# Another SBUF phase for the split-off high halves of the weights and for the expert coefficients

### What is the reference?

```python
proj = h @ w_in                          # 1024 x 7696, twice; 1024 x 9232 once
x = x + gt1 * ((g_dn * y_dn + g_sb * y_sb) @ w_out)
f = (silu(h @ w1) * (h @ w3)) @ w2       # dense layer, 1024 x 3584
...
q = hn @ w_query                         # peer: scores, top 16 of 128 x 128 pairs
act = gelu(einsum('bld,blhkd->blhk', hb, expert_down[ib]))
coef = gate * act
out = einsum('blhk,blhkd->bld', coef, expert_up[ib])
```

### Which lines change?

The program does the same instructions on the same tiles. `WEIGHTS_AT` goes from 192 to 64, so all high halves that use it begin at 64 modulo 256 (projections, branches, dense SwiGLU, third layer's projections, peer queries, and the expert rows of both peer stages); the low halves and the raw weights stay at 192, the activations at 128. The coefficients of the last stage go from 192 to 128. The address of the branches' high tile is written without the modulo, which for 64 gives the same form as before.

```diff
-WEIGHTS_AT, BLOCKS_AT, REST_AT = 192, 128, 192
+WEIGHTS_AT, BLOCKS_AT, REST_AT = 64, 128, 192
...
-        high = alias("weights_high", k.proj_at - (BLOCKS_AT - WEIGHTS_AT) % 256, [P, H, SLOT])
+        high = alias("weights_high", k.proj_at - BLOCKS_AT + WEIGHTS_AT, [P, H, SLOT])
...
-        self.coef_high = units("peer_coef_high", PEER_RAW + PEER_HIGH, 1, F32R, [P, 4, T])
-        self.coef_low = units("peer_coef_low", PEER_RAW + PEER_HIGH + 1, 1, F32R, [P, 4, T])
+        self.coef_high = units("peer_coef_high", PEER_RAW + PEER_HIGH, 1, F32R, [P, 4, T], (BLOCKS_AT - REST_AT) % 256)
+        self.coef_low = units("peer_coef_low", PEER_RAW + PEER_HIGH + 1, 1, F32R, [P, 4, T], (BLOCKS_AT - REST_AT) % 256)
```

### Where does the old version spend its time?

How to read it: one execution, slowest core, us unless ns; L and a number is a source line. 1 busy time by engine, 2 the same in 40 slices (tenths; PEclk the granted TensorE clock), 3 DMA queues, 4 the chain that set the end, 5 groups by cost and what they waited for, 6 DMA issues and landing times. The chain is left out here.

```text
span 3576.8 us, 54182 instructions
## 1 busy us (share of the span) xinstructions
PE 3323.9 (93%) x21481; PEld 2989.6 (84%) x21481; DVE 2520.4 (70%) x3069; ACT 1918.8 (54%) x2116; POOL 107.1 (3%) x56
## 2 busy tenths in 40 slices
PE   5989899899887899999999998997788999999999
PEld 5989899899887688888888887995688999968887
DVE  7866566487754788888888986644664887685665
ACT  3545444263653577767777764643533445554554
POOL 1000000010000011011101100000000000000000
PEclk9999999999997999999999999998999999999999
DMA  7730365458022699999999984551043555405554
GB/s 267 271 129 25 126 241 218 168 187 287 6 95 94 248 367 366 366 363 369 362 367 363 370 323 163 188 176 42 24 157 121 187 184 185 132 1 186 192 192 158
DMA packets 291524, 739.27 MB, mean 207 GB/s; under 512 B 12817, under 2 KB 12818, under 8 KB 285586
## 3 DMA queue, kind: packets, MB, share of 16 engines
q1 hardware_dynamic: 291346, 736.85, 57.8%
HBM read 735.75 MB, written 1.05 MB: 206 GB/s over the span
## 5 line engine op out<-in xcount | busy, mean ns | idle before, releaser
L2233 DVE TENSOR_TENSOR weight_ring_low<-weight_ring,weights_high 128x2048 fp32r<-128x2048 f32 x224 | 508.4, 2311 | 100.4 <-ACT weights_high L2170 99.6
L2170 ACT ACTIVATE weights_high<-weight_ring 128x2048 fp32r<-128x2048 f32 x224 | 415.8, 1908 | 3.0 <-DMA weight_ring<-in_moe_w 3.0
L2098 PE MATMUL psum_all<-weight_ring_low,expert_in_turn_high 128*128 128x512 f32 x896 | 350.8, 392 | 0.0
L3378 PE MATMUL psum_all<-peer_h_high,expert_rows_high 128*128 128x256 f32 x1024 | 287.8, 281 | 5.1 <-DVE expert_rows_low L3426 5.1
L3378 PE MATMUL psum_all<-peer_h_low,expert_rows_high 128*128 128x256 f32 x1024 | 287.4, 281 | 0.0
L3378 PE MATMUL psum_all<-peer_h_high,expert_rows_low 128*128 128x256 f32 x1024 | 287.4, 281 | 0.0
L477 PE MATMUL psum_all<-h_high_projections,high_projections 128*128 128x256 f32 x960 | 273.0, 284 | 13.2 <-DVE h_low_projections L342 10.3
L477 PE MATMUL psum_all<-h_low_projections,high_projections 128*128 128x256 f32 x960 | 270.5, 282 | 0.0
L477 PE MATMUL psum_all<-h_high_projections,weight_ring_low 128*128 128x256 f32 x960 | 270.4, 282 | 0.0
L2233 DVE TENSOR_TENSOR weight_ring_low<-weight_ring,first_weights_high 128x2048 fp32r<-128x2048 f32 x112 | 257.6, 2340 | 2.4 <-issue 2.4
L3400 ACT ACTIVATE expert_rows_high<-expert_rows 128x1024 fp32r<-128x1024 f32 x128 | 135.5, 1060 | 183.6 <-PE psum_all L3378 181.6
(11 more groups left out here) (660 smaller groups left out, 9313.1 us busy)
## 6 DMA issues: line engine op xcount, KB each, us to landing
weight_ring<-in_moe_w SPq DMA_DIRECT2D x336, 1024.0 KB, 5.3
weight_ring<-in_w_in SPq DMA_DIRECT2D x48, 2048.0 KB, 8.5
expert_rows<-in_peer_down SPq DMA_DIRECT2D x128, 512.0 KB, 3.2
expert_rows<-in_peer_up SPq DMA_DIRECT2D x128, 512.0 KB, 3.2
weight_ring<-in_ffn_halves SPq DMA_DIRECT2D x42, 1024.0 KB, 6.1
branch_out<-in_ada_w SPq DMA_DIRECT2D x64, 512.0 KB, 9.9
weight_ring<-in_w_out SPq DMA_DIRECT2D x6, 2048.0 KB, 8.9
weight_ring<-in_ada_w SPq DMA_DIRECT2D x4, 2048.0 KB, 14.1
```

The source lines that it names most:

```text
L2098: mm = pe.matmul(k.ps[:, q, :], x[:, c], w[:, c], start=(c == 0 and n == 0), stop=(c == KC - 1 and n == 2))
L2170: act.activation(high[q][:, h * HALF:(h + 1) * HALF], k.ring[:, q, h * HALF:(h + 1) * HALF], ACT.Copy).then_inc(high_made[q], 1)
L2233: dve.tensor_tensor(k.low[:, q, part], k.ring[:, q, part], high[q][:, part].bitcast(F32), ALU.subtract).then_inc(low_made[q], 1)
L3378: mm = pe.matmul(half(k.ps, 2 * (s % 3)), w, x[:, c], start=(c == 0 and q == 0), stop=(c == KC - 1 and q == 2))
```

### How fast was the old version?

| | |
|---|---|
| median of three runs | 3563.49 us (3560.65 to 3578.56) |
| profiled execution, own time | 3578.56 us |
| its span | 3576.8 us |
| mean granted TensorE clock | 0.97 |
| PE busy | 3323.9 us, 93% |
| PE weight load busy | 2989.6 us, 84% |
| VectorE busy | 2520.4 us, 70% |
| ScalarE busy | 1918.8 us, 54% |
| HBM read | 735.75 MB, 206 GB/s over the span |

### What was predicted before the run?

TensorE was taken to bound the stretches where the change acts; half of at most 41 us from slow-paced matmuls was counted as gained, 3563 - 20 = 3543 us, with a range from 3518 to 3592 us.

### Did it help?

Run time went up by 0.58%.

The changed kernel takes 3587.66 us (median of five runs, 3580.46 to 3599.81) beside 3569.47 us for the kernel before on the same chip (five runs): ratio 1.0058, interval 1.0030 to 1.0087. It is slower by about 20 us. The profiled execution of each was one of its longer ones (3597.54 us, span 3595.8 us after; 3578.56 us, span 3576.8 us before); the spans differ by 19.0 us.

A forecast was written before the change was run, and what follows sets the result against it.

The forecast's parts named there:

- What bounds the stretches: Dense stretches where the change acts: TensorE's busy time fills the window at full clock; only operand reading speed can change.
- VectorE's splits win nothing: VectorE's splits: 2292 and 2287 ns for 2048 elements, no collision of inputs to win back, and not the bound.
- Two paces, about 4.6 ns apart, and at most 41 us of room: 256-column matmuls: 116.3 against 111.7 ns each; 8800 at the slow pace x 4.6 ns = 41 us at most.
- The new placement cures half of the slow matmuls: Slow-pace matmuls: half of 41 us counted on, as low halves, one load in three, stay at 192; 3563 - 20 us.
- The last stage is untouched: Last stage, 512 columns with all operands at 192 before the change: nothing expected there.
- The way to the other side, about 3590 us: Fast stretches, last stage included, lose 4.6 ns a matmul, 18 us; part of the others 4.6 ns more; slower, chance 0.31.
- the rival: Strongest case for slower: new placement costs fast stretches 18 us and part of the others more, about 3590 us; chance 0.31.

### Why was the prediction wrong?

The prediction said 3543 us, faster by 20 us, as the likeliest case; the changed kernel took 3587.66 us beside 3569.47 us, 0.58% slower. The main cause is that the new placement modulo 256 bytes (high halves at 64, low halves at 192, activations at 128; coefficients at 128) makes TensorE's own matmuls follow each other more slowly. In bare streams of matmuls, without the rest of the kernel, this placement of coefficients and rows gives 230.0 ns a 512-column matmul instead of 226.7, and that of weights and activations gives 118.9 ns in 16 of 29 streams of 256-column matmuls, where the old placement gave 117.8 in 2 of 29 and 113.3 in the others. With no other engine at work it was 12 of 23 against 2 of 23. In the whole kernel the high halves moved alone took 3601.23 us beside 3569.93 us (ratio 1.0090, interval 1.0070 to 1.0109); the coefficients moved alone took 3576.52 us (ratio 1.0012), which the noise covers, but slowed the last stage's matmuls from 226.7 to 228.9 ns.

- **What bounds the stretches: right.** TensorE's busy time fills the windows at the full granted clock, and with no instruction added the change moved only TensorE's time: busy 3347.6 us instead of 3323.9, VectorE 2520.4 both times.
- **VectorE's splits win nothing: right.** 2292 and 2293 ns for 2048 elements.
- **Two paces, about 4.6 ns apart, and at most 41 us of room: right in kind, the room a little smaller.** The distances are 113.3 and 117.8 ns, and the profile before has 7723 slow matmuls that cost 34.2 us, where the prediction had 8800 and 41 us. The room was real: with the high halves at 64 and the activations moved to 0 as well, at most 548 of 11589 matmuls were slow and the kernel took 3557.57 us beside 3572.54 us (ratio 0.9960).
- **The new placement cures half of the slow matmuls: this step failed.** The prediction took half of the 41 us as gained because the high halves move and the low halves, one weight load in three, stay. No row stood under it: the trace before shows one placement only of the 256-column matmuls that the change touches, so neither that placement matters nor which one is better could be read from it. It went the other way twice: the slow pace grew from 117.8 to 118.9 ns, which is 1.1 ns on 9056 matmuls, 10 us; and 1333 more matmuls were slow in the profiled execution, at 4.5 ns 6 us. The 118.9 ns came back in every slow stream of this placement, but how many matmuls pay it, and so both sums, differ between executions. That the new placement falls into the slow pace more readily is shown by the streams.
- **The last stage is untouched, "I expect nothing there": this failed too.** It went from 226.7 to 230.0 ns a matmul over 1536 matmuls, 348.1 to 353.1 us, 5.0 us of the difference. Bare streams with this placement stood at 230.0 ns in nine trials of nine, so this part doesn't depend on how a stretch starts. With the coefficients moved alone the stage took 351.4 us, with the high rows moved alone 356.0 us.
- **The way to the other side, about 3590 us: the right places, the wrong sizes.** It let the fast stretches and the last stage lose 4.6 ns a matmul, 18 us, and part of the other matmuls a further 4.6 ns. In the profiles the last stage lost 3.3 ns, 1333 more matmuls were slow, and the slow pace grew by 1.1 ns. That 3587.66 us lies next to 3590 is partly luck: counted from the 3563.49 us of the first three runs the rival was 26.5 us, and the medians differ by 18.2 us.

A clue was misread. The same line, on tiles at fixed addresses, ran at both paces within one stage. Placement alone can't explain that: there are two steady ways to run the same instructions, and something else picks between them. A stretch starts at one and keeps it, in line L3378 for more than 200 us, until a pause or another kind of matmul comes between; after the same six transposes the kernel before went from slow to fast and the changed one from fast to slow. With the high halves moved but the coefficients left, the profiled execution ran the whole of the peer stage's line L3378 fast, while after the change, with its operands placed the same, 2476 of 3050 ran slow. So the pace of a stretch in one profile doesn't tell its placement. Nor did the projections at 282 ns beside the third layer's at 276 ns, which are placed alike. It is not an even draw either: in the four profiles with the activations at 128 the projections of the first two layers were slow in 78 to 98% of their matmuls, those of the third layer in 11 to 50%.

The Trainium skill, "SBUF — State Buffer", section "SBUF: two separate sides", says that TensorE, ScalarE and VectorE's own port pair never wait on anyone, and the table in its part "A bandwidth-pool intuition that's wrong (but worth ruling out)" says that LDWEIGHTS, the load of the weights, has a second, independent read port. The first agrees with the streams, whose levels are the same with ScalarE, VectorE and loads beside them. The second doesn't bring independence of addresses: the streams with all operands at one phase take 120.0 ns and those with high weights at 64, low weights at 192 and activations at 0 take 113.3; the measurement decides. That the weight loads and the moving operands meet in SBUF, as the prediction supposed, is still the plain guess, and no run here separates it from another cause inside TensorE.

What stays open: what in the whole kernel picks the pace of a stretch with the old placement. Two thirds of its 256-column matmuls were slow in the profiled execution, while bare streams with this placement were slow in 2 of 29. Waits that are already satisfied may have a part in it (2 of 10 with them, 0 of 19 without), but both of those streams were slow from their start, and in no stream did a later wait change the pace.

### What carries over to other kernels?

Where TensorE's busy time fills its windows, measure the distance between the starts of matmuls and not their durations: levels such as 117.8 and 118.9 ns repeat to 0.1 ns and tell two placements apart in one profile, where a stretch happens to run slow. How many stretches do so takes several executions or many streams. Try placements first as streams of bare matmuls, all three operands' phases together, as one run gives a dozen of them and the 512-column ones held in the whole kernel to 0.1 ns: that operands lie at different phases doesn't make them fast (high weights 192, low weights 192, activations 0 took 117.8 ns). Give each pattern its own best phases: the same constants that made the 256-column stretches fast (high weights 64, low weights 192, activations 0) put the last stage at 230.0 ns, against 226.7 with all its operands alike.

### What did the runs show of the hardware?

- In no dense stretch of these runs did 256-column or 512-column fp32r matmuls, each with its weight load, follow each other closer on average than 113.3 and 226.7 ns, at the 2.4 GHz level with the granted clock at 1.00. That is 1/16 over 256 / 2.4 = 106.7 and 512 / 2.4 = 213.3 ns. At the 1.2 GHz level, as in the kernel before where the profile grants 0.50 of the clock, the distance was 213.3 ns for 256 columns, which is 256 / 1.2 with nothing on top (window, length, busy us with the number of matmuls, granted clock, DMA share, GB/s):

```profile
2577.00:2581.00 4.00, 4.00 (x21) 0.50 0.00 0
```

  The Trainium skill, "TensorE: Matmul & The Clock Gate", section "Wait — 56ns, not 53.3ns?", gives N / 2.4 GHz and a fixed 2.5 ns; its lack of any surplus at the low clock agrees, the 6.6 and 13.4 ns here don't, and they double with the columns; the measurement decides.
- For 256 columns the same phase for all three operands is the worst measured (120.0 ns, at 192 and at 64), while for 512 columns with the coefficients stationary it is the best measured (226.7 ns).
- With the same addresses a dense stream can have two steady paces (113.3 and 117.8 ns, or 113.3 and 118.9) and keeps the one that it starts with; high weights at 0, low at 192, activations at 128 even had three (117.8, 118.7 and 120.0). Six short transposes between two dense stretches were enough to change the pace.
